# A two-layer hybrid encoder on eight cores: another order of weight splits, latent scaling, bias tables and output products in layer 2

## The edit

In layer 2 it alters the order of work on every engine and adds no arithmetic. At the border, half 1 of the first unit's low weights goes behind the last bias row on GpSimd, and VectorE multiplies the last row by the gain before the second tile's low part. In the gate units, VectorE makes half 1 of `ag1`'s low weights after the third latent sum, and the root and the scaling go behind the weights of `bg`. GpSimd makes half 0 of the first output unit's low weights after three edge tables, not before them. The output products of tile 0 are finished before those of tile 1 in the last two units; VectorE makes both halves of the last unit's low weights, and TensorE waits for each half by itself (this last in layer 1 too).

```diff
--- before.py
+++ after.py
@@ -303,6 +303,8 @@
 
 def out_order(s):
     n, lag = NQ[s], 1
+    if s:
+        return [(u, t) for u in range(2) for t in range(n)] + [(u, t) for t in range(n) for u in (2, 3)]
     return [(u, t) for u in range(2) for t in range(n)] + [x for t in range(n + lag) for x in ((2, t), (3, t - lag))
                                                            if 0 <= x[1] < n]
 
@@ -1082,13 +1084,12 @@
 
                 for n, t in out_order(s):
                     i = NI + n
-                    if t == 0:
-                        for hf in range(2):
-                            pe.wait_ge(w_split[hf], split_no[s, f"o{n}"])
                     ps = wait_free(pe, ("out", s, n, t))
                     if n == 0:
                         pe.wait_ge(o_split, 2 * ln_no[s, t] - 1)
                     for h in range(2):
+                        if t == 0:
+                            pe.wait_ge(w_split[h], split_no[s, f"o{n}"])
                         if n == 0 and h == 1:
                             pe.wait_ge(o_split, 2 * ln_no[s, t])
                         products(("out", s, n, t), ps[:, 0:UW], h,
@@ -1185,6 +1186,11 @@
                 ps = wait_full(act, key)
                 dst = TOKEN_UNITS[u][0]
                 nc.scalar.activation(hT[:, t, dst + cols.start:dst + cols.stop], ps[:, cols], ACT.Copy).then_inc(free(key), 1)
+
+            def rms_sqrt(s):
+                n = NT + NQ[s]
+                act.wait_ge(bt_ms, s + 1)
+                nc.scalar.activation(rms[:, 1, 0:n], rms[:, 0, 0:n], ACT.Sqrt).then_inc(bt_sqrt, 1)
 
             for s in range(RUNS):
                 if s == 0:
@@ -1266,6 +1272,8 @@
                         continue
                     if i:
                         split_high(s, i + 1)
+                    if s and u == "ag1":
+                        rms_sqrt(s)
                     if u in GATE_UNITS:
                         if u == "cg":
                             act.wait_ge(rope_k_done, s + 1)
@@ -1314,10 +1322,8 @@
                         act.dma_start(t5row, t5_neg[:, :]).then_inc(pre_t5, 16)
                         for l in range(DEPTH):
                             act.dma_start(rpb_pad[l].rearrange("h r c -> (h r) c"), pad_neg[:, l, :]).then_inc(pre_scr, 16)
-                    if after_rms(s, u):
-                        n = NT + NQ[s]
-                        act.wait_ge(bt_ms, s + 1)
-                        nc.scalar.activation(rms[:, 1, 0:n], rms[:, 0, 0:n], ACT.Sqrt).then_inc(bt_sqrt, 1)
+                    if s == 0 and after_rms(s, u):
+                        rms_sqrt(s)
                 for ph in PHASES:
                     U = units_of(ph, s)
                     if ph == "B":
@@ -1534,6 +1540,20 @@
 
             layer_ln = (ln_stat, ln_sqrt, ln_coef)
 
+            def latent_scale(s):
+                dve.wait_ge(bt_sqrt, s + 1)
+                n = NT + NQ[s]
+                m, sd, y_, r = (rms[:, k, 0:n] for k in range(4))
+                link(nc.vector.reciprocal(y_, sd))
+                link(nc.vector.tensor_tensor(r, y_, y_, ALU.mult))
+                link(nc.vector.tensor_tensor(r, r, m, ALU.mult))
+                link(nc.vector.tensor_scalar(r, r, -0.5, 1.5, ALU.mult, ALU.add))
+                link(nc.vector.tensor_tensor(y_, y_, r, ALU.mult))
+                for t, c0, w, k in latents(s):
+                    lat = hT[:, t, H_BT + c0:H_BT + c0 + w]
+                    last = nc.vector.tensor_scalar(lat, lat, rms[:, 2, k:k + 1], None, ALU.mult)
+                last.then_inc(bt_scaled, 1)
+
             def row_left_stats(s, t):
 
                 for m in (0, 1):
@@ -1593,16 +1613,19 @@
 
                     norm_coef(layer_ln, k)
                     low_part(s, 0)
-                    low_part(s, 1)
                     norm_gain(ln_norm, ln_gain, z_place(last), k, qkC[:, 0, :])
-                    for t in range(2, NT):
+                    for t in range(1, NT):
                         low_part(s, t)
+
+                    dve.wait_ge(w_split[1], split_no[s, units(s)[0]])
                     split_low(dve, s, 1, 1)
                 for i, u in enumerate(in_units(s)):
                     if s == 0 and i < 2:
                         continue
-                    if i:
+                    if i and not (s and u == "ag0"):
                         split_low(dve, s, i + 1, 1)
+                    if s and u == "ag1":
+                        latent_scale(s)
                     if s == 0 and i == 2:
                         dve.wait_ge(pre_const, PRE_CONSTS)
                         places.extend(dve.value_load(place[0:1, t:t + 1], min_val=0, max_val=NT - 1) for t in range(NT))
@@ -1656,20 +1679,11 @@
                                 op1=ALU.add, accum_out=rms[:, 0, k:k + 1])
                             if n + 1 < len(latents(s)):
                                 link(last)
+                            if s and n == 2:
+                                split_low(dve, s, in_units(s).index("ag1"), 1)
                         last.then_inc(bt_ms, 1)
-                    if after_rms(s, u):
-                        dve.wait_ge(bt_sqrt, s + 1)
-                        n = NT + NQ[s]
-                        m, sd, y_, r = (rms[:, k, 0:n] for k in range(4))
-                        link(nc.vector.reciprocal(y_, sd))
-                        link(nc.vector.tensor_tensor(r, y_, y_, ALU.mult))
-                        link(nc.vector.tensor_tensor(r, r, m, ALU.mult))
-                        link(nc.vector.tensor_scalar(r, r, -0.5, 1.5, ALU.mult, ALU.add))
-                        link(nc.vector.tensor_tensor(y_, y_, r, ALU.mult))
-                        for t, c0, w, k in latents(s):
-                            lat = hT[:, t, H_BT + c0:H_BT + c0 + w]
-                            last = nc.vector.tensor_scalar(lat, lat, rms[:, 2, k:k + 1], None, ALU.mult)
-                        last.then_inc(bt_scaled, 1)
+                    if s == 0 and after_rms(s, u):
+                        latent_scale(s)
                 for ph in PHASES:
                     U = units_of(ph, s)
                     if ph == "B":
@@ -1730,6 +1744,10 @@
                 for n, t in out_order(s):
                     key = ("out", s, n, t)
                     if t == 0 and n in (1, 2):
+                        if s and n == 2:
+
+                            dve.wait_ge(w_split[0], split_no[s, "o2"])
+                            split_low(dve, s, NU - 1, 0)
                         split_low(dve, s, NI + n + 1, 1)
                     if (n, t) == (0, 0 if s else NQ[s] // 2):
                         split_low(dve, s, NU - 3, 1)
@@ -1823,6 +1841,7 @@
                             nc.gpsimd.tensor_tensor(row, row, pre_b, ALU.add).then_inc(first_done, 1)
                 else:
                     bias_rows(s - 1, range(NQ[s - 1] - 1, NQ[s - 1]))
+                    split_low(pool, s, 0, 1)
                 for i in range(NI):
                     if i > (0 if s else 1):
                         split_low(pool, s, i, 0)
@@ -1833,7 +1852,8 @@
                     pool.wait_ge(pre_const, PRE_CONSTS)
                 rotate((hT[:, 0:NT, H_BT + BT_KR:H_BT + BT_KR + 16], hT[:, 0:NT, H_BT + BT_KR + 16:H_BT + BT_KR + 32]),
                        cos[:, :, :], sin[:, :, :], [rope_k[:, k, 0:NT, :] for k in range(4)], rope_k_done)
-                split_low(pool, s, NI, 0)
+                if s == 0:
+                    split_low(pool, s, NI, 0)
                 U = units_of("AC", s)
                 for hf in range(0 if s else 2):
                     pool.wait_ge(w_split[hf], split_no[s, "o0"])
@@ -1888,6 +1908,8 @@
                         if U[i + 2] in edge_units[s]:
                             edge_bias(i + 2)
                         (sink_column if U[i + 2][0] == "A" else window_bias)(i + 2)
+                    if s and i == 0:
+                        split_low(pool, s, NI, 0)
                 turned = 0
                 for kind, t in latent_order(s):
                     if kind == "latT" and rope_heads(s) == 1:
@@ -1919,13 +1941,12 @@
                         gather_rows(z_place(l), t, z_loaded[s][l])
                 for g in range(len(b_units(s)) // 4):
                     spread_rinv(s, "B", g)
-                for i in range(NI + 1, NU):
+                for i in range(NI + 1, NU - 1 if s else NU):
                     split_low(pool, s, i, 0)
                 if s + 1 < RUNS:
                     pool.wait_ge(lnp_loaded, 32 * (s + 1))
                     bias_rows(s, range(NQ[s] - 2))
-                    for hf in range(2):
-                        split_low(pool, s + 1, 0, hf)
+                    split_low(pool, s + 1, 0, 0)
                     bias_rows(s, range(NQ[s] - 2, NQ[s] - 1))
                 else:
```

## The computation

```python
def encoder_layer(x, t5_table, w_in, w_uq, q_norm_g, kv_norm_g, w_uk, w_uv, sink, rpb, w_out, ln_g, ln_b):
    h = x @ w_in
    (a_q, a_k, a_v, a_g, b_cq, b_ckv, b_kr, b_g, c_q, c_k, c_v, c_g) = jnp.split(h, split_at, axis=-1)
    oa = window_attn(a_q, a_k, a_v, sink, t5_table) * jax.nn.silu(a_g)   # 8 heads, +-128 tokens, shared relative bias
    ob = mla(b_cq, b_ckv, b_kr, ...) * jax.nn.silu(b_g)                  # rms_norm of the latents, rotary key, dense
    oc = neighborhood_attn(c_q, c_k, c_v, rpb) * jax.nn.silu(c_g)        # 2-D windows with a learned bias
    o = jnp.concatenate([oa, ob, oc], axis=-1) @ w_out
    return layer_norm(DEEPNORM_ALPHA * x + o, ln_g, ln_b)
```

## Baseline

| what | before |
|---|---|
| median of 3 runs (lowest to highest) | 898.67 us (874.68 to 978.86) |
| the profiled execution's own time | 871.98 us |
| its span (slowest core; all cores 865.7 to 870.2) | 870.2 us |
| busy: TensorE, VectorE, ScalarE, GpSimd | 827.5, 457.8, 380.7, 256.6 us |
| chain that ended last, by engine | PE 82%, ACT 6%, DVE 5%, POOL 4%, issue 3%, DMA 1% |

### Its profile

The page is one execution under the profiler, slowest core; times in us unless marked ns, Lnnn a source line. Parts: engine busy times, 40 slices in busy tenths (PEclk is TensorE's granted clock), DMA queues, the critical chain, the costliest instruction groups (busy, mean ns, idle before and its releaser), DMA issues.

```text
span 870.2 us, 15657 instructions; the slowest of 8 cores (865.7 to 870.2 us)
## 1 busy us (share of the span) xinstructions
PE 827.5 (95%) x6066; PEld 700.7 (81%) x6066; DVE 457.8 (53%) x954; ACT 380.7 (44%) x793; POOL 256.6 (29%) x385
## 2 busy tenths in 40 slices
PE   5999999999999999999999999999989999997984
PEld 4898888898887666765688888999989998764884
DVE  5762101124423788775755656426763326675656
ACT  5443212112423666768655546112444315466541
POOL 0362101111121444683300000213533312977023
PEclk9999999999999999999999999999999999899998
DMA  8524252333420960211300001515243825470121
GB/s 240 210 102 140 53 82 63 103 104 103 140 61 1 174 125 2 82 56 49 121 2 1 2 2 49 137 34 152 98 121 108 190 67 159 98 177 7 61 81 49
DMA packets 77849, 78.45 MB, mean 90 GB/s; under 512 B 13647, under 2 KB 72096, under 8 KB 77776
## 3 DMA queue, kind: packets, MB, share of 16 engines
q1 hardware_dynamic: 75952, 72.07, 31.0%
q10 hardware_dynamic: 1536, 4.33, 1.3%
q0 software_dynamic: 288, 1.05, 0.4%
HBM read 66.10 MB, written 17.23 MB: 96 GB/s over the span
## 4 chain that ended last, share of the span: by engine, by line
PE 82%; ACT 6%; DVE 5%; POOL 4%; issue 3%; DMA 1%; ACTq 0%; DVEq 0%; POOLq 0%
PE psum L800 56%; PE psum L956 10%; PE psum L925 9%; PE psum L906 5%; POOL gT L1781 1%; PE psum L966 1%; ACT kB_hi L1330 1%; DMA ident<-c_ident 1%; POOL w_lo L684 1%; ACT kB_hi L1343 1%; ACT ckvT L1346 1%; POOL qA L1822 1%; ACT w_hi L1174 1%; POOL qA L1823 0%; DVE gT L1413 0%
## 5 line engine op out<-in xcount | busy, mean ns | idle before, releaser
L800 PE MATMUL psum<-w_hi,x_hi 128*128 128x256 f32 (+4 forms) x624 | 176.8, 283 | 4.9 <-DVE x_lo L1448 2.9
L800 PE MATMUL psum<-w_hi,x_lo 128*128 128x256 f32 (+4 forms) x624 | 175.5, 281 | 0.0
L800 PE MATMUL psum<-w_lo,x_hi 128*128 128x256 f32 (+4 forms) x624 | 175.5, 281 | 0.0
L800 PE MATMUL psum<-x_hi,w_hi 128*128 128x512 f32 (+2 forms) x424 | 153.2, 361 | 2.5 <-issue 2.1
L800 PE MATMUL psum<-x_hi,w_lo 128*128 128x512 f32 (+2 forms) x424 | 151.9, 358 | 0.0
L800 PE MATMUL psum<-x_lo,w_hi 128*128 128x512 f32 (+2 forms) x424 | 147.0, 359 | 0.0
L684 POOL TENSOR_TENSOR w_lo<-w_stage,w_hi 128x1024 fp32r<-128x1024 f32 (+1 forms) x29 | 57.9, 2005 | 264.7 <-ACT w_hi L1174 264.7
L800 PEld LDWEIGHTS psum<-w_hi,x_hi 128*128 128x128 f32 x624 | 119.0, 191 | 6.6 <-issue 2.5
L684 DVE TENSOR_TENSOR w_lo<-w_stage,w_hi 128x1024 fp32r<-128x1024 f32 (+1 forms) x29 | 49.9, 1735 | 137.3 <-ACT w_hi L1174 137.3
L800 PEld LDWEIGHTS psum<-w_lo,x_hi 128*128 128x128 f32 x624 | 117.7, 189 | 0.1
L800 PEld LDWEIGHTS psum<-w_hi,x_lo 128*128 128x128 f32 x624 | 117.7, 189 | 0.0
(11 more groups left out here) (203 smaller groups left out, 1425.1 us busy)
## 6 DMA issues: line engine op xcount, KB each, us to landing
w_stage<-w_in SPq DMA_DIRECT2D x20, 512.0 KB, 4.9
w_stage<-w_in SPq DMA_DIRECT2D x26, 256.0 KB, 4.4
rpb_tile<-rpb_col SPq DMA_DIRECT2D x24, 192.0 KB
toep<-rpb_tile SPq DMA_DIRECT2D x4, 1152.0 KB, 14.3
qA<-w_in SPq DMA_DIRECT2D x14, 256.0 KB, 4.2
w_stage<-w_out SPq DMA_DIRECT2D x12, 256.0 KB, 4.4
w_stage<-w_out SPq DMA_DIRECT2D x6, 512.0 KB, 5.5
hT<-x_dram SPq DMA_DIRECT2D x5, 512.0 KB, 7.4
```

Source lines behind the costliest of these rows:

```text
L800: last = nc.tensor.matmul(out, w, x, start=(n == 0 and part != 1), stop=(n == len(pairs) - 1 and part != 0))
```

## Forecast, written ahead of the run

TensorE was taken to bound the kernel nearly everywhere, so only layer 2's gaps and the tail could shrink: 3.2 + 0.5 + 1.5 + 2.2 = 7.4 us of 872 (0.85%); predicted 866 us, range 860 to 875.

## On the chip

New time over old: 0.9928, so faster.

| what | before | after |
|---|---|---|
| median of 34 runs | 873.71 us | 868.15 us |
| ratio of the undisturbed runs | | 0.9928, 95% interval 0.9906 to 0.9949 |
| the profiled execution's span, slowest core (median of the eight) | 870.2 us (867.5) | 867.2 us (862.7) |

The kernel became 0.72% faster, 6 us of 871, with an interval from 4.5 to 8.2 us. In some runs of either kernel a die's cores show a lower clock and the time is longer; the ratio leaves those runs out.

A forecast was written before the change was run, and what follows sets the result against it.

The forecast's parts named there:

- Tail: Layer 2's last output rows: GpSimd, with tile 0 a product sooner, is nearly done beside VectorE's last operations; about 2.2 us saved.
- The feared other side: VectorE late with both halves of the last output weights, table order opening a gap, gaps costing clock: about 875 us.
- Border: Layer 1 to layer 2: last bias some 2 us sooner, moved half then delays the first product; 1.5 us saved.
- Gate units: Layer 2's gate projections: 2.1 us wait and about 1.6 us lost clock, less about 0.5 us for later waits: 3.2 us.
- Table order: Layer 2's first edge tables: output unit's low part moves behind three tables, next scores wait there instead; 0.5 us gained.

## Afterwards

### Why the time came out as forecast, and two of its steps did not

The kernel became 0.72% faster, 6 us, where 7.4 us (0.85%) had been forecast. The largest single cause is the tail: with nothing changed but the order of the output products and who makes the last unit's low weights, the time from VectorE's sum for the last product to the end fell from 12.1 to 9.5 us. The gate units brought 1.6 us, the border 0.6 to 1.7 us, the table order nothing or a loss. The forecast's 7.4 us lies inside the runs' interval of 4.5 to 8.2, with one step twice too large and one of the wrong sign. That they did not carry it out of the interval is in part luck: by the stretches of the profiled pair the change brought 4.4 us. (The 866 us that were named lie 1.4 us above 872 less 7.4.)

**Tail: forecast 2.2 us, measured 2.6 in the profiles and 2.3 to 2.6 alone. Right in size and mechanism.** The forecast was that VectorE's operations on the last rows are slow only because GpSimd works beside them. Before, GpSimd multiplied and biased tile 0's rows while VectorE did the same with the last rows:

```profile
859.30 2.34 POOL L1935 TENSOR_TENSOR hT<-hT,qkC 128x1024 f32<-128x1024 f32 x1 [8.63 <-ACT hT L1104]
861.72 2.67 POOL L1936 TENSOR_TENSOR hT<-hT,qkC 128x1024 f32<-128x1024 f32 x1
```

VectorE's second operation, 0.75 us by itself, was started at 862.23 and ended at 864.94, 0.55 us behind GpSimd's end at 864.39. After the change, with tile 0 a product sooner, GpSimd is done at 860.64:

```profile
855.84 2.38 POOL L1956 TENSOR_TENSOR hT<-hT,qkC 128x1024 f32<-128x1024 f32 x1 [11.11 <-ACT hT L1105]
858.30 2.34 POOL L1957 TENSOR_TENSOR hT<-hT,qkC 128x1024 f32<-128x1024 f32 x1
```

Now only VectorE's first operation meets it, and ends at 861.19, again 0.55 us behind GpSimd. The 2.71 us became 0.75 on all eight cores. The Trainium skill, page "SBUF — State Buffer", section "Who interferes with whom", says that a VectorE instruction with two inputs in SBUF and a GpSimd instruction that reads SBUF exclude each other for a whole instruction, by the order of issue; this trace agrees, with 2.71 us beside GpSimd and 0.75 us without it. The feared other side, VectorE late with both halves of the last output weights, did not come: it makes both from 847.79 in 2.36 us, and the output products take 23.5 us as before.

**Border: forecast 1.5 us, measured 1.3 on the mean of the profiles, 1.7 on the cores whose clock kept 1.00, 0.6 at a clock of 0.81. About right.** The forecast moved one of GpSimd's two halves of the next weights behind the last bias row. Before, VectorE's multiplication of the seventh row by the gain took 3.14 us beside GpSimd's second half of weights, after it 1.17 us:

```profile
628.50 3.14 DVE L1413 TENSOR_TENSOR gT<-gT,qkC 128x1024 f32<-128x1024 f32 x1
```

```profile
629.26 1.17 DVE L1419 TENSOR_TENSOR gT<-gT,qkC 128x1024 f32<-128x1024 f32 x1
```

The last bias row starts at 634.04 where it started at 635.62, in an execution in which layer 1 ended 0.75 us later: 2.3 us sooner, as forecast. The moved half then stands from 636.36 to 638.75 ahead of the first product and takes part of it back, as forecast too.

**Gate units: forecast 3.2 us, measured 1.6 with that order alone. The step that failed is the sum of a wait and the lost clock behind it as two full gains, with only 0.5 us off for later waits.** With nothing changed but the order in the gate units, the time from VectorE's last copy of a token unit to the first transposed latents fell from 62.3 to 60.7 us. The forecast took 2.1 us of TensorE's wait for the second gate unit's low weights and 1.6 us of lower clock behind it as gains. The eight cores of the kernel before show what each is worth, as behind the same wait the clock fell to 0.50 on three of them and held on five. On core 0 it held, and TensorE then waited 1.25 us for the third gate unit's low weights. The column in brackets is TensorE's idle time before the product:

```profile
727.86 0.36 PE L800 MATMUL psum<-x_hi,w_hi 128*128 128x256 f32 x1 [2.13 <-issue]
...
735.00 0.36 PE L800 MATMUL psum<-x_hi,w_hi 128*128 128x256 f32 x1 [1.25 <-issue]
```

The second group of early scores (score products that TensorE makes among the gate products) begins 24.1 us behind VectorE's last copy of a token unit on core 0, and 24.1 us on the slowest core, whose clock fell. What set that time was VectorE: it makes the third gate unit's weights only behind the scaling, at 733.68, whatever TensorE does until then. (One small operation of that scaling, on 128x10 elements, takes 2.41 us from 728.99 beside GpSimd's half of weights, where it takes 0.17 us without one beside it.) Up to there the lower clock on the slowest core only filled a wait that core 0 has anyway. It is not free behind that: on the slowest core the gate products come later to ScalarE, which copies the fourth gate unit's weights 1.5 us later, GpSimd's half follows, and the edge tables that the first scores need come 0.7 us later. The first transposed probabilities, on core 0 and on the slowest core:

```profile
748.72 0.52 PE L925 MATMUL psum<-ident,gT 128*128 128x128 f32 x3 [0.48 <-issue]
```

```profile
751.37 0.52 PE L925 MATMUL psum<-ident,gT 128*128 128x128 f32 x3 [1.29 <-issue]
```

That is 28.40 and 29.10 us behind the last token copy. The three cores whose clock fell show 29.10 to 29.15, the five others 28.19 to 28.42. So the lower clock had cost 0.7 us by then and not 1.6, and on five cores of eight there was none to win back. After the change VectorE's work is as much, and the wait stands one and two units later (core 0 again):

```profile
730.09 0.36 PE L802 MATMUL psum<-x_hi,w_hi 128*128 128x256 f32 x1 [0.47 <-issue]
...
737.67 0.36 PE L802 MATMUL psum<-x_hi,w_hi 128*128 128x256 f32 x1 [1.69 <-issue]
```

The second of these is for the last input unit, whose low weights VectorE makes behind the ten scalings:

```profile
730.97 4.27 DVE L1554 TENSOR_SCALAR hT<-hT,rms 128x128 f32<-128x128 f32 x10
735.16 1.02 DVE L1652 SCALAR_TENSOR_TENSOR gT<-tanh_g,gT 128x256 f32<-128x256 f32 x2
736.10 1.47 DVE L686 TENSOR_TENSOR w_lo<-qA,w_hi 128x1024 fp32r<-128x1024 f32 x1
```

So core 0's waits went from 3.4 us to 2.2 us, a gain of 1.2. The rest of the 1.6 us that the gate order alone brought on the mean fits the lower clock, which then falls on none of six cores between the last token copy and the first probabilities. The forecast had seen the later waits and put them at 0.5 us; they are 2.2 us where 1.25 stood before.

**Table order: forecast a gain of 0.5 us, measured none by itself (ratio 1.0018, interval 0.9994 to 1.0041) and a loss of 0.7 us in its stretch beside the rest. Wrong sign on the mean.** The forecast moved GpSimd's half of the first output unit's low weights from before the edge tables to behind the third, and did see that the fourth table would now meet it. What it missed is the price of that: TensorE is stopped a second time, as it waits for the score bound (which VectorE takes of each row's scores and table). With the whole change the first probabilities come 2.0 us sooner on the mean, then the fourth score bound is late by 1.2 us on core 0 and 2.3 us on the slowest core, and the clock can fall behind it. Core 0 before and after, the same two stretches (third column from the end: granted clock):

```profile
748.00:752.00 4.00, 3.02 (x16) 1.25 (x15) 1.88 (x6) 3.01 (x10) 4.00 (x13) 1.00 0.00 0
752.00:756.00 4.00, 2.61 (x30) 1.89 (x30) 3.69 (x11) 2.56 (x9) 3.54 (x11) 1.00 0.37 115
```

```profile
748.00:752.00 4.00, 2.80 (x16) 1.68 (x18) 2.80 (x8) 2.56 (x9) 3.54 (x11) 0.80 0.22 65
752.00:756.00 4.00, 4.00 (x36) 3.34 (x34) 1.76 (x8) 2.46 (x8) 3.74 (x11) 0.77 0.95 215
```

On the two cores of the changed kernel whose clock held there, the whole from the last token copy to the latent attention takes 60.3 and 60.4 us; on the six where it fell, 61.3 to 63.3; before the change 61.7 to 63.9. With the table order undone and the rest kept it takes 61.0 us on the mean, against 61.6. With the same weights put behind eleven tables and not three, that wait is gone and it takes 59.3 us. By itself the table order gained 0.9 us on three cores whose clock had held behind the wait for the second gate unit, and lost 0.7 to 2.1 us on three whose clock had fallen there, as GpSimd's tables were late already. So in this stretch the place, not the idea, was wrong: behind the third table TensorE waits for the next one, behind the eleventh it does not. The times do not show it: medians of 883.68 us with the order undone and 882.12 us behind eleven tables, on a chip on which the changed kernel was not run.

**What stays open.** The stretches sum to 4.4 us, the runs say 4.5 to 8.2; the rest may lie in layer 1's ends, which scatter by several microseconds between cores, or in the pair of executions that was profiled, whose own times lie 2.9 us apart. Why the clock falls on one core and holds on another behind the same wait is open as well, and so is how much of the table order's loss of 0.7 us reaches the time.

### What to carry to other kernels

A wait and the lower clock behind it do not simply add: compare a core whose clock fell with one whose clock held, at several later events. Where both reach an event at the same time, another engine sets it, and moving that engine's work moves the wait; where they do not, the difference is what the clock costs, here 0.7 us and not 1.6. Work that is put behind a critical start should go to where the consumer has work in store, not into the next place in the order. At the very end of a kernel, see what GpSimd does beside VectorE's last operations: starting it one product sooner was worth more here (2.6 us) than the new order of the gate units or of the border.

### What the runs showed of the hardware

In the tail, VectorE's operations on two operands from SBUF that met a GpSimd operation ended 0.55 us behind GpSimd's end in all three cases on the slowest core (862.19, 864.94 and 861.19 us against 861.64, 864.39 and 860.64), though they had started 0.81, 0.51 and 1.41 us behind GpSimd's start; the other cores show the same 0.55 us.

The lower clock of 0.50 shows on some cores of one execution and not on others, behind the same instructions: in the kernel before TensorE waited 1.9 to 2.1 us on the eight cores for the second gate unit's weights, and behind that wait three cores fell to 0.50 and five held 1.00; the first transposed probabilities came 0.7 us later on the three. With the table order alone the same parting led to a second one: the cores that had fallen waited 2.1 to 2.2 us for the fourth score bound and fell again, the others waited 0.4 to 0.6 and held, and their stretches differ by 2.3 to 3.8 us. The Trainium skill, page "TensorE: Matmul & The Clock Gate", Part 1, says that recent activity sets one of two levels of the clock; the traces agree, with 0.50 and 1.00 in neighbouring stretches, and show 0.81 besides. That clock of 0.81 came on most cores of the chip that ran the experiments, from about 540 to 702 us; where it came later or not at all, it did so on both cores of a pair (2 and 3, or 4 and 5).
